# Side transfers of a decoder layer cut into pieces between the matmul blocks

**Profile.** How to read it: one execution, slowest core, us unless ns; L and a number is a source line. 1 busy time by engine, 2 the same in 40 slices (tenths; PEclk the granted TensorE clock), 3 DMA queues, 4 the chain that set the end, 5 groups by cost and what they waited for, 6 DMA issues and landing times.

```text
span 2370.3 us, 57900 instructions
## 1 busy us (share of the span) xinstructions
PE 2352.3 (99%) x23341; PEld 2320.5 (98%) x23341; DVE 1456.6 (61%) x1998; ACT 983.6 (41%) x1264; POOL 83.1 (4%) x137
## 2 busy tenths in 40 slices
PE   9999999999999999999999999999999999999999
PEld 8999999999999999999899999999999999999999
DVE  6555455555557578677667776766555555545554
ACT  5343333433334444455222336544333333333333
POOL 0000000000002100000000000120000000000000
PEclk9999999999999999899999999999999999999999
DMA  7666566555555845344433636655555555555555
GB/s 239 207 223 211 178 221 240 183 181 178 183 169 180 264 160 187 118 138 142 139 103 112 223 119 193 223 178 181 183 183 180 179 184 178 185 178 180 183 169 170
DMA packets 123043, 428.28 MB, mean 181 GB/s; under 512 B 14344, under 2 KB 20616, under 8 KB 122000
## 3 DMA queue, kind: packets, MB, share of 16 engines
q1 hardware_dynamic: 117504, 393.49, 50.8%
q0 software_dynamic: 5392, 32.63, 4.1%
HBM read 415.20 MB, written 21.33 MB: 184 GB/s over the span
## 4 chain that ended last, share of the span: by engine, by line
PE 93%; DVE 2%; ACT 2%; DMA 1%; issue 1%; DVEq 1%; SPq 0%; ACTq 0%
PE bank L268 30%; PE bank L269 29%; PE bank L270 29%; PE bank L1232 3%; DVE wlo L241 1%; DMA raw<-in_weights 1%; ACT whi L235 1%; PE bank L1416 0%; DMA x<-in_x 0%; PE bank L1551 0%; PE bank L1366 0%; PE bank L1274 0%; PE bank L1342 0%; PE bank L1359 0%; PE bank L1567 0%
## 5 line engine op out<-in xcount | busy, mean ns | idle before, releaser
L241 DVE TENSOR_TENSOR wlo<-raw,whi 128x1024 fp32r<-128x1024 f32 (+3 forms) x794 | 914.1, 1155 | 624.8 <-ACT whi L235 623.0
L268 PE MATMUL bank<-hhi,whi 128*128 128x264 f32 x4048 | 1166.5, 288 | 3.2 <-DVE wlo L241 2.9
L235 ACT ACTIVATE whi<-raw 128x1024 fp32r<-128x1024 f32 (+3 forms) x794 | 792.6, 1001 | 905.7 <-PE bank L270 873.4
L269 PE MATMUL bank<-hlo,whi 128*128 128x264 f32 x4048 | 1150.5, 284 | 0.0
L270 PE MATMUL bank<-hhi,wlo 128*128 128x264 f32 x4048 | 1149.2, 284 | 0.0
L268 PEld LDWEIGHTS bank<-hhi,whi 128*128 128x128 f32 x4048 | 765.6, 189 | 15.4 <-issue 7.2
L269 PEld LDWEIGHTS bank<-hlo,whi 128*128 128x128 f32 x4048 | 766.2, 189 | 0.9
L270 PEld LDWEIGHTS bank<-hhi,wlo 128*128 128x128 f32 x4048 | 762.4, 188 | 0.0
L268 PE MATMUL bank<-mhi,whi 128*128 128x264 f32 x1408 | 399.5, 284 | 0.0
L270 PE MATMUL bank<-mhi,wlo 128*128 128x264 f32 x1408 | 398.9, 283 | 0.0
L269 PE MATMUL bank<-mlo,whi 128*128 128x264 f32 x1408 | 398.9, 283 | 0.0
(11 more groups left out here) (269 smaller groups left out, 1684.3 us busy)
## 6 DMA issues: line engine op xcount, KB each, us to landing
raw<-in_weights SPq DMA_DIRECT2D x666, 512.0 KB, 3.3
raw<-in_weights SPq DMA_DIRECT2D x64, 384.0 KB, 3.1
out_skv<-in_cache POOLq DMA_DIRECT2D x16, 512.0 KB, 3.8
raw<-in_weights SPq DMA_DIRECT2D x32, 256.0 KB, 3.1
raw<-in_weights SPq DMA_DIRECT2D x32, 192.0 KB, 2.5
side<-stg POOLq DMA_DIRECT2D x18, 132.0 KB, 3.8
gates<-side POOLq DMA_DIRECT2D x1, 2376.0 KB, 13.5
x<-in_x SPq DMA_DIRECT2D x4, 528.0 KB, 6.9
```

The source lines that it names most:

```text
L235: act.activation(whi[:, u % RING, 0:n], raw[:, u % RING, 0:n], ACT.Copy).then_inc(hi_done, 1)
L241: dve.tensor_tensor(wlo[:, s, 0:n], raw[:, s, 0:n], whi[:, s, 0:n].bitcast(F32), ALU.subtract).then_inc(lo_done, 1)
L268: pe.matmul(bank[:, 0:T], hi, xhi[:, k], start=(k == 0), stop=False)
L269: pe.matmul(bank[:, 0:T], hi, xlo[:, k], start=False, stop=False)
```

**Timings so far.**

| what | value |
|---|---|
| median of the timed runs | 2362.1 us |
| profiled execution, and its span | 2372.22 us, 2370.3 us |
| PE busy in the span | 2352.3 us (99%) |
| DVE, ACT busy | 61%, 41% |
| mean DMA rate | 181 GB/s |
| x out: size, issue to landing | 2112 KB, 10.0 us |
| key cache in | 1688 KB, 10.8 us |
| samples' states in | 2048 KB, 10.4 us |
| attention keys and values out (`out_pkv`) | 1536 KB, 8.1 us |
| PE waits for ACT at L1359 (low-rank products), once | 2.8 us |
| PE waits for DVE `ak` L1134, once | 2.3 us |

**Task.**

```python
x = x + swiglu_half_ffn(x, ffn1_norm, ffn1_w_in, ffn1_w_out)          # 2048 -> 2 x 5632 -> 2048
h = rms_norm(x, mix_norm)
proj = h @ w_in                                                       # r|k|v|low ranks, q|k|v, gates
o_a, shift_new, wkv_new = rwkv7_mixer(p_rwkv, shift_prev, wkv_prev, ...)   # samples start from wkv_prev
q, k, v = (t.reshape(B, T, ATT_HEADS, ATT_HEAD_DIM) for t in jnp.split(p_att, 3, axis=-1))
o_b, new_bufs = dilated_attention(q, k, v, positions, kv_pasts, q_norm, k_norm)   # samples read the caches
merged = g_a * (o_a @ w_branch_rwkv) + g_b * (o_b @ w_branch_attn)
x = x + merged @ w_out
x = x + swiglu_half_ffn(x, ffn2_norm, ffn2_w_in, ffn2_w_out)
```

**Modification.** x goes out in four pieces, one behind each of the three low-rank blocks and the first q,k,v block; the key cache comes in by four pieces behind q,k,v blocks 2, 4, 6 and 8, and the two halves of the value cache behind blocks 10 and 12. The samples' states come in by four pieces, each with a semaphore of its own, from the last r,k,v block on. Both halves of the split of the attention output, and the zeroing of `state`, move up: the split to the end of the last r,k,v slot, the zeroing to the first gate block. One drain of VectorE is gone and one of ScalarE is added.

```diff
@@ -545,8 +545,9 @@
             return bank[:].rearrange("p (j n) -> p j n", n=C)
 
 
-        par_in, mix_in, rope_in, amask_in, cache_in, sst_in, late_in, gates_in, x_back = map(sem, (
-            "par_in", "mix_in", "rope_in", "amask_in", "cache_in", "sst_in", "late_in", "gates_in", "x_back"))
+        par_in, mix_in, rope_in, amask_in, cache_in, late_in, gates_in, x_back = map(sem, (
+            "par_in", "mix_in", "rope_in", "amask_in", "cache_in", "late_in", "gates_in", "x_back"))
+        sst_in = [sem(f"sst_in{q}") for q in range(4)]
         x_out, pkv_out, kvs_out, swkv_out, mixst, kvcopy = map(sem, (
             "x_out", "pkv_out", "kvs_out", "swkv_out", "mixst", "kvcopy"))
         stg_free, spilled = sem("stg_free"), sem("spilled")
@@ -612,10 +613,15 @@
             gp.dma_start(cossin[:], ins["consts"][:, COS0:MASK0].rearrange("p (g n) -> p g n", g=2)).then_inc(rope_in, 16)
             squares(gp, 1)
             gp.wait_ge(h_done, 2 * DT)
-            gp.dma_start(xs, x[:]).then_inc(x_out, 16)
-            gp.wait_ge(x_out, 16)
-            gp.dma_start(kca[:], ins["kcache"]).then_inc(cache_in, 16)
+            for q in range(4):
+                evicted(gp, *(("lora", 0), ("lora", 1), ("lora", 2), ("qkv", 0))[q])
+                gp.dma_start(xs[:, 4 * q:4 * q + 4], x[:, 4 * q:4 * q + 4]).then_inc(x_out, 16)
+            gp.wait_ge(x_out, 64)
+            for q in range(4):
+                evicted(gp, "qkv", 2 + 2 * q)
+                gp.dma_start(kca[:, 2 * q:2 * q + 2], ins["kcache"][:, 2 * q:2 * q + 2]).then_inc(cache_in, 16)
             for h in range(2):
+                evicted(gp, "qkv", 10 + 2 * h)
                 for g in range(3):
                     gp.dma_start(vca[h][0:KEYS[g], :, g], ins[f"vcache{g}"][:, h]).then_inc(cache_in, 16)
             gp.sem_inc(stg_free, 2)
@@ -629,9 +635,12 @@
             gp.wait_ge(kvs_out, 48)
             gp.wait_ge(u_pe, 3)
             gp.dma_start(amask[:], ins["consts"][:, MASK0:].rearrange("p (g n) -> p g n", g=3)).then_inc(amask_in, 16)
-            gp.wait_ge(ob_done, 1)
-            gp.wait_ge(prep, RT)
-            gp.dma_start(sst[:], ins["swkv"]).then_inc(sst_in, 16)
+            gp.wait_ge(kk_done, RT)
+            gp.wait_ge(value_pe, HPG)
+            for q in range(4):
+                if q:
+                    gp.wait_ge(half_done, 2 * (FIRST["rkv"] + 3 * RT - 1) + 1 + q)
+                gp.dma_start(sst[:, 2 * q:2 * q + 2], ins["swkv"][:, 2 * q:2 * q + 2]).then_inc(sst_in[q], 16)
             gp.wait_ge(shift_v, 3 * RT + 3)
             gp.dma_start(outs["last"], last[:]).then_inc(mixst, 16)
             for n in range(SPILL):
@@ -718,7 +727,7 @@
                 if 11 <= m <= 20 and m % 3 == 2:
                     scaled(m // 3 - 3)
                 if m == 2:
-                    act.wait_ge(cache_in, 112)
+                    act.wait_ge(cache_in, 160)
                     act.wait_ge(q_add, 2 * AT)
                     for g in range(3):
                         ins_ = act.activation(new_keys(g), qkv[:, AT + 2 * g:AT + 2 * g + 2, SEQ:T], ACT.Copy)
@@ -752,6 +761,10 @@
                         probs_act(hh)
                     elif m == 14 + 3 * hh:
                         values_act(hh)
+                if m == 3 * RT - 1:
+                    act.wait_ge(u_vec, 5)
+                    act.drain()
+                    act.activation(obh[:], ob, ACT.Copy).then_inc(ob_high, 1)
                 if m == 11:
                     act.activation(wdec[:], wlog[:, :, SEQ:T], ACT.Exp, scale=-DECAY)
                 if m in SUMS_AT:
@@ -761,8 +774,6 @@
                 hi("gates", n, 0)
                 if n == 0:
                     rkv_shift(3 * RT - 1)
-                    act.wait_ge(u_vec, 5)
-                    act.activation(obh[:], ob, ACT.Copy).then_inc(ob_high, 1)
                 hi("gates", n, 1)
             for c in range(NCH):
                 b = SPILL0 + 4 * c
@@ -913,7 +924,7 @@
                     q_normed(n - 6)
 
             dve.wait_ge(mix_in, 32)
-            dve.wait_ge(x_out, 16)
+            dve.wait_ge(x_out, 64)
             dve.wait_ge(lora_out, 2 * RT)
             for m in range(3 * RT):
                 lo("rkv", m, 0)
@@ -964,6 +975,9 @@
                 for hh in range(HPG):
                     if m == 10 + 3 * hh:
                         masked(hh)
+                if m == 3 * RT - 1:
+                    dve.wait_ge(ob_high, 1)
+                    dve.tensor_tensor(obl[:], ob, obh[:].bitcast(F32), ALU.subtract).then_inc(ob_done, 1)
 
             for n in range(SPILL0):
                 lo("gates", n, 0)
@@ -975,11 +989,7 @@
                 lo("gates", n, 1)
                 if n == 0:
                     rkv_mixed(3 * RT - 1)
-                else:
-                    dve.wait_ge(ob_high, 1)
-                    dve.tensor_tensor(obl[:], ob, obh[:].bitcast(F32), ALU.subtract).then_inc(ob_done, 1)
                     dve.wait_ge(pkv_out, 16)
-                    dve.drain()
                     dve.memset(state[:], 0.0).then_inc(state_done, 1)
             for c in range(NCH):
                 chunk_dve(c)
@@ -1175,8 +1185,6 @@
                 dve.tensor_tensor(state[:], state[:], bcast(pend[:, :, c], C), ALU.mult).then_inc(state_done, 1)
 
         def sample_u(j):
-            if j == 0:
-                dve.wait_ge(sst_in, 16)
             dve.drain()
             dve.wait_ge(su_pe, j + 1)
             dve.tensor_tensor(st[:], A4[3][:].rearrange("p (b n) -> p b n", n=HD), bcast(iclr[:, j, SEQ:T], HD), ALU.mult
@@ -1500,8 +1508,7 @@
                     per_head(m1_of)[0].then_inc(m1_pe, 1)
                 elif lv == 2:
                     pe.wait_ge(kt_out, c + 1)
-                    if c == 0:
-                        pe.wait_ge(sst_in, 16)
+                    pe.wait_ge(sst_in[c], 16)
                     m1_end, su = per_head(m1_of, removed(2 * c))
                     m1_end.then_inc(m1_pe, 1)
                     su.then_inc(su_pe, 1)
```

**Forecast.** TensorE, busy for 99% of the span, was taken to bound the kernel. From 2362.1 us, 6.1 us (q,k,v start) and 2.2 us (first chunk's entry) came off, states counted as nothing: 2353.8 us, range 2350.5 to 2358.0.

**After the run.** New time over old: 0.9981, so close to no change.

In interleaved runs the kernel took 2362.59 us before (21 runs, 2359.06 to 2367.72) and 2357.8 us after the change (21 runs, 2355.41 to 2361.08). The ratio is 0.9981, with a 95% interval of 0.9975 to 0.9987: 4.8 us less by the medians. The gain of 0.19% is just under the 0.2% above which the prediction put its chance of 0.85. The profiled executions differ by more, 2370.3 against 2358.1 us of span, that is 12.2 us.

The account below looks back on a forecast made before the run.

Parts of the forecast that it names:

- both places: Start of the q,k,v blocks (6.1 us to gain) and entry into the first chunk (2.2 us), where TensorE idles.
- the first stall: Start of the q,k,v blocks: 2.82 us idle plus 3.3 us lost at half clock, about 6.1 us to gain.
- x going out in one piece and the caches behind it: Start of q,k,v blocks: x in one transfer, key cache at once after, a weight tile lands late; pieces keep room.
- 16.44 us: Start of the q,k,v blocks: how late the prediction said a weight tile lands on the chain.
- The low clock: After the idle time at the q,k,v start: 6.6 us at half speed, of which 3.3 us is lost.
- The chunk's entry: First chunk: TensorE 2.27 us idle behind VectorE; moving the attention output's split one slot earlier gives 2.2 us.
- the step that put the states' transfer at nothing: Samples' states in halves and earlier, out of a stretch with DMA 0.90 busy; TensorE did not wait, counted nothing.
- held back weights: Rival: pieces delay weights in several q,k,v blocks, each dip dropping the clock; 2366.0 us, chance of slower 0.03.
- The spells of half clock that the range was widened for: Other short low-clock spells elsewhere could come or go by some 2 us each, hence 2350.5 to 2358.0 us.
- faster by over 0.2%: Whole kernel: outcome given chance 0.85, against 0.12 for within 0.2% and 0.03 for slower.

**Why the prediction found both places but not what they were worth.**

- **The size of the first stall is the step that failed.** The prediction took 6.1 us for the stall near 816 us, read from one profiled execution before. That execution was not a typical one: it took 2372.22 us where the timed median was 2362.1, and more than any of the 21 interleaved runs (2367.72 at most). Five profiled executions with the caches loaded at once behind x, of four kernels, lost 6.1, 4.5, 1.8, 0 and 0 us there, 2.5 us on average (against the 19.2 us that the low-rank matmuls at this place take undisturbed). With only x and the caches put into pieces the kernel took 2360.11 us against 2362.05 (ratio 0.9993, 0.9985 to 1.0002), and with only the caches spaced 2358.54 against 2360.38 (0.9993, 0.9984 to 1.0002): about 1.9 us each time, where 6.1 were counted.
- **Main cause of the measured outcome.** The kernel gained 4.8 us because it no longer has late weights at the start of the q,k,v blocks and has a shorter entry into the first chunk; by the medians these are two shares of about 2 us each. The first is the stall behind the heap of cache loads, which was there in three profiled executions with the heap and missing in two; with the caches spaced the slowest half of a weight block landed in 5.3 to 6.5 us in three profiles, against 12.9 to 16.9 us in the five with the heap. The second is the entry: with x and the caches back in one heap the changed kernel still took 2359.81 us against 2362.05 (0.9991, 0.9982 to 0.9999). That there was a gain is clear of the noise, and so, barely, is this second share; the interval of the first share alone reaches past 1 in both of its runs. The halves are thus a split by medians that the profiles support, not one that the intervals prove.
- **Why the stall varies.** The traces read as a threshold. Weights run three halves ahead, so a late half should cost nothing until that reserve is used up. The slowest half landed after 16.9 and 16.0 us where TensorE waited 2.8 and 2.3 us, after 14.8 us where it waited 1.1, and after 14.6 and 12.9 us where it did not wait at all. The timed runs fit this but do not show it: 35 of the kernel before spread from 2357.87 to 2369.15 us, while 11 with x and the caches in pieces, on the same chip, lie between 2357.12 and 2362.08. But 12 runs of the changed kernel with the heap put back reach no higher than 2363.04 us, and fewer runs show fewer high ones. The Trainium skill, page "DMA: Bandwidth & Descriptors", section "Queues, rings and completion order", says that each DMA engine takes turns between the queues that have work for it, packet by packet. The traces fit this, since a weight half lands in 3.1 us at best and needed up to 16.9 us with the cache loads queued beside it; the turns themselves are not seen. What makes the same heap move 221 GB/s in one execution and 260 in another (804 to 808 us, DMA share 1.02 in both) was not found.
- **Which transfer was to blame.** The prediction named x going out in one piece and the caches behind it. Only the second holds for the stall. With x in one transfer and the caches spaced no stall was seen; a half took up to 9.6 us to land while x went out, and at most 5.3 us after that. With x sent twice ahead of the heap the time stayed at 2360.16 us against 2360.38. Spacing the loads was the whole of this part as far as the times can tell, and cutting x bought nothing measurable. The prediction also read the chain wrongly: 16.44 us was how long the transfer of the weight half took there, not how late it was; against halves that landed in some 3.3 us it was late by about 13 us.
- **The low clock.** The prediction counted 3.3 us for matmuls at the lower of the two clock levels (1.2 instead of 2.4 GHz) after the idle spell. The shares of its three windows (0.88, 0.50, 0.77) give 6.8 us at the lower level, not 6.6, and so 3.4 us lost; for that trace this was right. But the clock is part of what varies: after 2.3 us of idle time in a second execution of the same kernel it was low for half as long (3.4 us by the clock shares), and after 1.1 us in the changed kernel with the heap put back it did not fall. Nor did it fall after the 2.2 to 2.3 us of idle time at the chunk's entry (1.00 in the windows behind it in every profile that has this wait). The clock may be much of the timed gain as well: the runs with only the caches spaced had a mean granted clock of 0.9982 against 0.9974 beside them, an estimated 1.9 us of 2360, and those with x and the caches in pieces 0.9978 against 0.9974, an estimated 0.9 us. Whether that is the clock behind this stall or behind others is not shown.
- **The chunk's entry, forecast at 2.2 us, was 1.5 us in the profiles.** The distance from the first head products to the first product behind the masks was 12.5 to 12.6 us in all five profiled executions that kept the old split. With the split alone moved it was 12.1 us and no gain in time can be seen (ratio 1.0001, 0.9990 to 1.0011). With the states' early pieces as well it was 11.1 us, and 11.2 with the heap of x and caches put back. The wait for VectorE did vanish as predicted, but 1.66 us of waiting behind nothing that the profile shows took its place while the single 2048 KB load of the states had the DMA engines at 1.02. With the states in four pieces, issued from 1100.8 to 1106.4 us, it was 0.65 us. So the step that put the states' transfer at nothing (the prediction spoke of halves, the change has four pieces), as TensorE had not waited for it, looks like a second miss: moved up with the split in one piece, the transfer lay in the entry. No run had the states' pieces without the split, and the intervals of the runs with and without them overlap, so what they are worth in time stays open.
- **What held.** The two places were the right ones, and the way it went: faster. The low-rank matmuls took 19.1 to 19.2 us in every profile with spaced caches, so no piece held back weights for so long that TensorE waited. The spells of half clock that the range was widened for came and went: one from 1168 to 1180 us in the profile before was absent when the same kernel was profiled again. The time of 2357.8 us lies at the top edge of the range of 2350.5 to 2358.0, because its centre carried the 6.1 us; that it lies inside is owed to the width kept for other spells, not to the sum. The outcome held likeliest, faster by over 0.2%, was missed by a little: the gain was 0.19%, with an interval from 0.13% to 0.25%.

**What to carry to other kernels.**

Compare the profiled execution's own time with the timed median before sizing a stall from it: here it was 10 us longer, and of the 6.1 us of stall that it showed about 2 were there to be gained. Where loads run ahead through a ring of buffers, a late one may cost nothing in one execution and several us in the next; here a second profile of the unchanged kernel already showed 4.5 us in place of 6.1, and a span 8.5 us shorter. Try spacing secondary loads before cutting others up: here the loads queued at once behind one another went with the late weights, and the single store ahead of them did not.

**What the runs showed that was not expected.**

The Trainium skill, page "DMA: Bandwidth & Descriptors", section "Bandwidth", advises batches of 1 MiB or more for a good share of the peak rate. The trace agrees on the rate: 2112 KB of x landed in 10.0 us in one transfer, and a piece of 528 KB in 6.0. But here the rate of the side transfers was not what counted: pieces of 422 to 528 KB landed in 4.7 to 6.0 us, TensorE waited for none of them, and the kernel was faster.

A spell of half clock came in all eight profiles at the samples' value products, 192 matmuls of one column each, between 964 and 984 us. TensorE's busy time is 4.00 us in each of its windows and no wait stands there, so idle time was not what went before it. By the clock shares it cost 5.1 us in four of the profiles, before and after among them, and 3.4 us in the other four; this difference of 1.7 us between executions is nearly as large as each share of the gain.

A sequence of many small matmuls waits at one place in every profile, for nothing that the profile shows: 1.8 us in the middle of the samples' scores before, 1.6 us after, 1.3 to 1.6 us in the other kernels. At the chunk's entry such a wait was 1.66 us long beside the single load of the states and 0.65 us with the load in early pieces. That may point to something that these stretches of TensorE themselves need from the DMA engines. The profile lists a queue of the kind `instruction`, and one packet of it lies ahead of the wait at the entry in both: at 1120.0 us, 0.8 us before the long wait began, and at 1119.8 us, 1.7 us before the short one. The profile does not tell which engine it serves, and no run here isolated it, so the cause stays open.
